# Latent attention: GpSimd rotates queries, normalises half the keys and forms two lower weight parts, and the projections stand one step sooner

### What does this kernel compute?

```python
kv = (rms_norm(kv_lat, kv_norm_g) @ w_kv_up).reshape(b, n, MLA_HEADS, MLA_NOPE + MLA_V)   # 16 heads, 64 + 64
k_nope = rms_norm(kv[..., :MLA_NOPE], kn_nope_g)
v = kv[..., MLA_NOPE:]
k_pe = rms_norm(k_pe, kn_rope_g)
k_pe = apply_axial_rope(k_pe, cos, sin)                                                    # own tokens only
q = (rms_norm(q_lat, q_norm_g) @ w_q_up).reshape(b, n, MLA_HEADS, MLA_NOPE + MLA_ROPE)     # 16 heads, 64 + 32
q_nope = rms_norm(q[..., :MLA_NOPE], qn_nope_g)
q_pe = rms_norm(q[..., MLA_NOPE:], qn_rope_g)
q_pe = apply_axial_rope(q_pe, cos[:, None, :], sin[:, None, :])

s = (jnp.einsum('bqhd,bkhd->bhqk', q_nope, k_nope)
     + jnp.einsum('bqhr,bkr->bhqk', q_pe, k_pe))
p = jax.nn.softmax(s.astype(jnp.float32) * scale, axis=-1).astype(v.dtype)
o = jnp.einsum('bhqk,bkhd->bqhd', p, v)
```

### Which lines change?

GpSimd gets three tasks in every group: it rotates the queries' rope part, multiplies the two later key tiles with their reciprocal roots, and (for the query weights of the third and fourth group) makes `w_lo`. VectorE applies the query gains straight from PSUM, while ScalarE squares the same bank, where before ScalarE copied it and squared the copy. The projections are moved: step 0 has both query projections, steps 1 to 4 one each of keys and values; sums, splits and squares stand a step or more earlier too. The spreading of the second half's sums moves from the end of a group to behind the turning of the next group's queries. Ahead of the first group, the split of the second query chunk is put between the other work, and each half of the queries is normalised and turned by itself.

```diff
@@ -452,13 +458,57 @@
...
+            def turned_queries(g, t):
+                def halves(ap, k):
+                    return ap.rearrange("p h (a k d) -> p h a k d", a=2, k=2)[:, :, :, k, :]
+                def tabs(name):
+                    return table(name, ROPE, j=ROPE * t).rearrange("p (o d) -> p o d", o=1)
+                src, tmp = qg[:, t, :, NOPE:QK], qr_t[:, t, :, :]
+                pool.wait_ge(q_gained, 2 * g + t + 1)
+                pool.tensor_tensor(halves(tmp, 0), halves(src, 1), halves(tabs("sinm"), 0).to_broadcast([P, GH, 2, 8]), ALU.mult)
+                chained(pool.tensor_tensor(halves(tmp, 1), halves(src, 0), halves(tabs("sinm"), 1).to_broadcast([P, GH, 2, 8]), ALU.mult))
+                chained(pool.tensor_tensor(src, src, tabs("cosm").to_broadcast([P, GH, ROPE]), ALU.mult))
+                pool.tensor_tensor(src, src, tmp, ALU.add).then_inc(q_rotated, 1)
+            def late_keys(g):
+                pool.wait_ge(keys_recip, g + 1)
+                for tt in range(NT, 2 * NT):
+                    k = kg[:, tt, :, 0:NOPE]
+                    rstd = stat[:, GQ + NT * GH + GH * tt:GQ + NT * GH + GH * tt + GH].rearrange("p (a o) -> p a o", o=1)
+                    pool.tensor_tensor(k, k, rstd.to_broadcast([P, GH, NOPE]), ALU.mult).then_inc(late_keys_ready, 1)
+            def query_weights_low(g):
+                c = STREAM.index(("mla_q", g, WQ, False))
+                k = WEIGHT_AT.index(c)
+                pool.wait_ge(lo_ready, 2 * k)
+                for half, (first, end) in enumerate(halves_of(WQ)):
+                    part = slice(first, end)
+                    pool.wait_ge(hi_ready, 2 * k + 1 + half)
+                    pool.tensor_tensor(w_lo[:, k % 2, part], raw[:, c % 2, part], w_hi[:, k % 2, part].bitcast(f32),
+                                       ALU.subtract).then_inc(lo_ready, 1)
+            late_keys(0)
+            for t in range(NT):
+                turned_queries(0, t)
+            for g in range(1, MH // GH):
+                for t in range(NT):
+                    turned_queries(g, t)
+                if g + 1 < MH // GH:
+                    query_weights_low(g + 1)
+                late_keys(g)
...
@@ -904,6 +955,10 @@
...
                 te.wait_ge(gemm_read, n.at("unit", 2))
+                taken = sum(k < NT for k in projected[:-1])
+                projected.append(j)
+                if taken:
+                    te.wait_ge(q_gained, taken)
                 b = bank[2 + j % 2]
...
@@ -945,18 +1000,24 @@
...
                 for tt in range(2 * NT):
+                    if tt < NT:
+                        te.wait_ge(qk_ready, n.step("qk"))
+                    else:
+                        te.wait_ge(late_keys_ready, NT * g + tt - NT + 1)
+                    turn([kg[:, tt, h, :] for h in range(GH)])
+                for t in range(NT):
                     te.wait_ge(qk_ready, n.step("qk"))
-                    turn([kg[:, tt, h, :] for h in range(GH)])
-                te.wait_ge(qk_ready, n.step("qk"))
-                for t in range(NT):
                     turn([qg[:, t, h, :] for h in range(GH)])
+                if g:
+                    spread_sums(g - 1, 1, mod_ps)
                 te.wait_ge(tr_read, n.at("tr"))
...
                 for u in range(8):
-                    if following and u < 6:
-                        project(u)
+                    if following:
+                        for j in ((0, 1), (2,), (3,), (4,), (5,), (), (), ())[u]:
+                            project(j)
                     te.wait_ge(probs_ready, 8 + n.step("probs"))
...
@@ -971,7 +1032,8 @@
...
                         spread_sums(g, 0, sums_of[0])
-                spread_sums(g, 1, sums_of[1])
+                if not following:
+                    spread_sums(g, 1, sums_of[1])
                 mla_values(g, 3, values_of[1], trs[7])
...
@@ -1408,21 +1471,19 @@
...
                 if j < NT:
-                    act.activation(qg[:, j, :, :].rearrange("p h d -> p (h d)"), b[:, 0:GH * QK], ACT.Copy).then_inc(gemm_read, 1)
+                    act.wait_ge(gsum_ready, n.at("gsum"))
+                    act.activation(sq[:, j * GH * QK:(j + 1) * GH * QK], b[:, 0:GH * QK], ACT.Square).then_inc(gemm_read, 1)
                 else:
...
-            def squares(queries):
+            def key_squares():
                 act.wait_ge(gemm_read, n.at("unit"))
...
                     act.wait_ge(gsum_ready, n.at("gsum"))
-                if queries:
-                    act.activation(sq[:, 0:NT * GH * QK], qg[:, :, :, :].rearrange("p t h d -> p (t h d)"), ACT.Square).then_inc(sq_ready, 1)
-                else:
-                    act.activation(sq[:, :].rearrange("p (a d) -> p a d", d=NOPE), kg[:, :, :, 0:NOPE].rearrange("p t h d -> p (t h) d"),
-                                   ACT.Square).then_inc(sq_ready, 1)
+                act.activation(sq[:, :].rearrange("p (a d) -> p a d", d=NOPE), kg[:, :, :, 0:NOPE].rearrange("p t h d -> p (t h) d"),
+                               ACT.Square).then_inc(sq_ready, 1)
                 n.step("gsum")
...
@@ -1450,8 +1511,8 @@
...
                                    ACT.Copy).then_inc(tr_read, 1)
-                if g == 0:
-                    first_query_roots()
+                    if g == 0 and tt == 1:
+                        first_query_roots()
                 for t in range(NT):
...
@@ -1468,20 +1529,21 @@
...
                         spread_copy(g, 2 * g, mod_ps, slice(0, SEQ))
+                    if u == 1 and following:
+                        take(1, g + 1)
+                        n.step("gsum")
                     if g and u == 1:
...
                         spread_copy(g + 1, 2 * g + 1, mod_ps, slice(0, P))
-                    if following and u < 6:
-                        if u == NT and g:
+                    for j in ((0,), (), (2, 3), (4,), (5,), (), (), ())[u] if following else ():
+                        if j == NT and g:
                             act.wait_ge(pv_done, 8 + 4 * g)
-                        take(u, g + 1)
-                        if u == 1:
-                            squares(True)
-                        if u == 3:
+                        take(j, g + 1)
+                        if j == 3:
                             split(width)
-                        if u == 5:
-                            squares(False)
+                        if j == 5:
+                            key_squares()
                 if following:
...
@@ -1496,19 +1558,20 @@
...
             n.step("unit", 4)
-            squares(False)
+            key_squares()
+            split(WQ, halves=(0,))
             act.wait_ge(gsum_ready, n.at("gsum"))
             part_roots(8, 24, NOPE)
-            for t in range(NT):
-                take(t, 0)
-            squares(True)
+            take(0, 0)
+            split(WQ, halves=(1,))
+            take(1, 0)
+            n.step("gsum", 2)
...
                 part_roots(24, 32, ROPE)
-                split(WQ)
...
@@ -2060,61 +2125,49 @@
...
-            def halves(ap, k):
-                return ap.rearrange("p h (a k d) -> p h a k d", a=2, k=2)[:, :, :, k, :]
-            def rotate(src, tmp, t, heads):
...
             QH, KH = NT * GH, 2 * NT * GH
-            qf = qg[:, :, :, :].rearrange("p t h d -> p (t h) d")
             def of_heads(first, heads):
...
-            def query_sums():
...
-            def query_gains():
...
-            def query_rotation():
-                for t in range(NT):
-                    last = rotate(qg[:, t, :, NOPE:QK], qr_t[:, t, :, :], t, GH)
-                chained(last)
+            def query_gains(t):
+                ve.wait_ge(gemm_read, n.step("unit"))
+                new = bank[2 + t][:, 0:GH * QK].rearrange("p (h d) -> p h d", h=GH)
+                ve.tensor_tensor(qg[:, t, :, 0:NOPE], new[:, :, 0:NOPE],
+                                 row("kn_nope", NOPE).rearrange("p (o d) -> p o d", o=1).to_broadcast([P, GH, NOPE]), ALU.mult)
+                ve.tensor_tensor(qg[:, t, :, NOPE:QK], new[:, :, NOPE:QK],
+                                 row("qn_rope", ROPE).rearrange("p (o d) -> p o d", o=1).to_broadcast([P, GH, ROPE]),
+                                 ALU.mult).then_inc(q_gained, 1)
+            def query_sums(first, end):
+                sf = sq[:, 0:QH * QK].rearrange("p (a d) -> p a d", d=QK)[:, first:end, :]
+                ve.tensor_reduce(stat[:, GQ + first:GQ + end], sf[:, :, 0:NOPE], AX.X, ALU.add)
+                ve.tensor_reduce(stat[:, GQ + QH + KH + first:GQ + QH + KH + end], sf[:, :, NOPE:QK], AX.X, ALU.add).then_inc(gsum_ready, 1)
...
-            def normalise():
+            def normalise_keys():
+                for tt in range(NT):
+                    k = kg[:, tt, :, 0:NOPE]
+                    ve.tensor_tensor(k, k, of_heads(QH + GH * tt, GH).to_broadcast([P, GH, NOPE]), ALU.mult).then_inc(qk_ready, 1)
+            def normalise_queries(g):
```

(113 more changed lines are left out.)

### What does the profiler show before the change?

How to read it: one execution, slowest core, us unless ns; L and a number is a source line. 1 busy time by engine, 2 the same in 40 slices (tenths; PEclk the granted TensorE clock), 3 DMA queues, 4 the chain that set the end, 5 groups by cost and what they waited for, 6 DMA issues and landing times.

```text
span 1417.7 us, 16585 instructions
## 1 busy us (share of the span) xinstructions
PE 1327.6 (94%) x6816; PEld 1065.0 (75%) x6816; DVE 838.3 (59%) x1170; ACT 553.0 (39%) x737; POOL 6.5 (0%) x20
## 2 busy tenths in 40 slices
PE   6999879999899999999999999999978878799998
PEld 5877658888777787867777777787866556688887
DVE  5665666668664455662525262527766676667777
ACT  5354354454421222422222222224545555554542
POOL 0000000000000000000000000000000000000000
PEclk9999989999999999999999999999989999899999
DMA  8436375544645532264545444322211130445541
GB/s 325 181 119 252 119 282 186 190 159 180 235 149 208 208 119 90 97 245 163 196 160 190 166 177 180 119 82 70 83 64 36 73 120 13 166 141 205 187 178 60
DMA packets 23926, 218.79 MB, mean 154 GB/s; under 512 B 3120, under 2 KB 8240, under 8 KB 10672
## 3 DMA queue, kind: packets, MB, share of 16 engines
q1 hardware_dynamic: 21472, 209.67, 40.1%
q10 hardware_dynamic: 1520, 4.98, 0.9%
q0 software_dynamic: 864, 3.15, 0.6%
HBM read 216.74 MB, written 1.05 MB: 154 GB/s over the span
## 4 chain that ended last, share of the span: by engine, by line
PE 73%; DVE 14%; ACT 6%; issue 4%; DMA 2%; SPq 0%; DVEq 0%; ACTq 0%
PE bank L503 18%; PE bank L505 17%; PE bank L504 17%; PE bank L515 7%; DVE w_lo L1569 5%; PE bank L516 4%; ACT w_hi L1069 3%; PE mod_ps L552 3%; PE turned L531 2%; PE bank L920 2%; DVE scaled L1610 2%; DVE gated L1924 1%; PE small L928 1%; DMA raw<-in_w_branch 1%; DVE h L1831 1%
## 5 line engine op out<-in xcount | busy, mean ns | idle before, releaser
L1569 DVE TENSOR_TENSOR w_lo<-raw,w_hi 128x2048 fp32r<-128x2048 f32 (+4 forms) x168 | 338.0, 2053 | 84.8 <-ACT w_hi L1069 84.8
L1069 ACT ACTIVATE w_hi<-raw 128x2048 fp32r<-128x2048 f32 (+4 forms) x168 | 280.1, 1715 | 206.5 <-PE bank L505 169.0
L503 PE MATMUL bank<-act_parts,w_hi 128*128 128x512 f32 (+1 forms) x600 | 225.1, 375 | 1.8 <-DVE act_parts L1594 1.8
L515 PE MATMUL bank<-act_parts,w_hi 128*128 128x512 f32 x608 | 216.6, 400 | 6.7 <-DVE act_parts L1594 4.2
L504 PE MATMUL bank<-act_parts,w_hi 128*128 128x512 f32 (+1 forms) x600 | 221.8, 370 | 0.0
L505 PE MATMUL bank<-act_parts,w_lo 128*128 128x512 f32 (+1 forms) x600 | 221.6, 369 | 0.0
L516 PE MATMUL bank<-act_parts,w_lo 128*128 128x256 f32 x608 | 171.4, 282 | 0.0
L503 PE MATMUL bank<-w_hi,h_hi 128*128 128x512 f32 x392 | 155.3, 396 | 7.0 <-DVE h_lo L1846 3.6
L504 PE MATMUL bank<-w_lo,h_hi 128*128 128x512 f32 x392 | 153.4, 391 | 0.0
L505 PE MATMUL bank<-w_hi,h_lo 128*128 128x512 f32 x392 | 153.2, 391 | 0.0
L515 PEld LDWEIGHTS bank<-act_parts,w_hi 128*128 128x128 f32 x608 | 115.5, 190 | 35.1 <-DVE act_parts L1594 4.6
(11 more groups left out here) (262 smaller groups left out, 1650.2 us busy)
## 6 DMA issues: line engine op xcount, KB each, us to landing
raw<-in_ffn SPq DMA_DIRECT2D x35, 2048.0 KB, 7.9
raw<-in_mlp SPq DMA_DIRECT2D x24, 2048.0 KB, 7.8
raw<-in_mod_gate SPq DMA_DIRECT2D x7, 2048.0 KB, 8.0
raw<-in_conv_in SPq DMA_DIRECT2D x8, 1536.0 KB, 7.3
raw<-in_w_gates SPq DMA_DIRECT2D x4, 2048.0 KB, 8.2
raw<-in_w_branch SPq DMA_DIRECT2D x4, 2048.0 KB, 7.9
raw<-in_mla_q SPq DMA_DIRECT2D x4, 1152.0 KB, 5.2
raw<-in_w_out SPq DMA_DIRECT2D x2, 2048.0 KB, 8.3
```

The source lines that it names most:

```text
L503: te.matmul(dst, sh, mh, start=(j == 0), stop=False)
L515: te.matmul(b[:, :].rearrange("p (a t) -> p a t", a=2), sh, act_parts[:, :, 0, j, :], start=(j == 0), stop=False)
L1069: act.activation(w_hi[:, s, part], raw[:, at % 2, part], ACT.Copy).then_inc(hi_ready, 1)
L1569: ve.tensor_tensor(w_lo[:, s, part], raw[:, at % 2, part], w_hi[:, s, part].bitcast(f32), ALU.subtract).then_inc(lo_ready, 1)
```

### How fast was the old version?

| | |
|---|---|
| median of 3 runs | 1421.31 us (1418.82 to 1421.77) |
| profiled execution: own time, span | 1419.54 us, 1417.7 us |
| TensorE (PE) busy | 1327.6 us, 94% |
| VectorE (DVE) busy | 838.3 us, 59% |
| ScalarE (ACT) busy | 553.0 us, 39% |
| GpSimd (POOL) busy | 6.5 us in 20 instructions |
| mean granted TensorE clock | 0.98 of full speed |
| latent attention from the last query projections before the first group to the last group's values | about 1034 to 1195 us of the span |

### What did the forecast say?

The prediction took TensorE's waits at the passages and before the first group as the bound, with ScalarE then setting the keys. It summed 9.5 + 2.5 - 1 = 11 us, so 1421.3 - 11 = 1410 us, range 1403.5 to 1416.

### Faster or slower?

Run time went down by 1.4%.

| | before | after |
|---|---|---|
| median | 1421.54 us (4 runs, 1418.82 to 1423.31) | 1399.67 us (4 runs, 1398.41 to 1401.77) |
| profiled execution: own time, span | 1419.54, 1417.7 us | 1398.41, 1396.6 us |
| TensorE busy | 1327.6 us | 1318.1 us |
| VectorE busy | 838.3 us | 828.5 us |
| GpSimd busy | 6.5 us | 35.9 us |

The ratio is 0.9856, with a 95% interval of 0.9836 to 0.9876: faster by 1.4%, some 21 us. The forecast was 1410 us, from 1403.5 to 1416; the kernel gained about twice what the sum gave.

The account below looks back on a forecast made before the run.

Parts of the forecast that it names:

- the sum: Whole change: 9.5 us at the passages plus 2.5 before the first group, less 1 for steps 5 to 7: 11 us.
- 3.5 us off each of two passages and 2.5 off the third: Passages between head groups: 9.5 us saved in all; the third gains less because VectorE keeps its wide split there.
- What sets the keys at a passage: At the first passage: ScalarE's last exponential, table load (1.28 us) and roots (about 0.5) set the keys, starting near 1082 to 1083.
- The lead-in: Before the first group: gains and rotation no longer stand in one row, taking 2.5 us off the 3.8 us wait.
- Removing the diagonal wait alone would bring little: At the passages: removing only TensorE's 8.7 us diagonal waits gains little, since the same VectorE queue makes the next keys.
- The loss of 1 us for steps without a projection: Steps 5 to 7: losing a projection that filled TensorE's waits for softmax costs about 1 us in all.
- Taking work off VectorE: VectorE's queue at the passages: weights (in two of three) and rotation leave it, so the next keys start sooner.
- GpSimd's prices: GpSimd's tasks: two late keys take at most 1.9 us, a chunk of weights at most 8.3 us.
- The feared way to slower: GpSimd and VectorE hold each other up, each passage grows 2 to 3 us net: about 1427 us; slower given 0.05.

### Why was the prediction wrong?

The direction was right, and so was the mechanism that was priced, a shorter queue at VectorE; the size was not: 11 us were forecast and about 21 measured. The gain has two causes. The larger is that VectorE's queue is short when TensorE comes to the joint between two head groups (the passage), and that the next group's projections stand sooner: 13.5 of the 22.1 us by which the changed stretch shrank in the traces. The other, 8.6 us, is TensorE's clock, which had fallen behind the old waits and now stays up. It is the main cause of what the forecast missed.

**The step that failed is the sum.** It took "3.5 us off each of two passages and 2.5 off the third", plus 2.5 ahead of the first group (the lead-in) and less 1 for steps left without a projection, and so priced only time in which TensorE waits. It had no term for what follows a wait. In the kernel before, the granted clock was 0.78 in the lead-in, 0.87 over the steps of group 1 and 0.71 in its passage; afterwards it is 1.00 in all three. With filler matmuls, whose results nobody reads, put into the old waits and all else as before, the clock was 1.00 there and the kernel took 1411.19 us against 1419.08 (ratio 0.9952, 0.9935 to 0.9969); in its trace lead-in and groups 1 to 3 shrank from 133.7 to 125.1 us. The changed kernel has 111.6. So of 22.1 us in the traces 8.6 are the clock; by the measured ratio it is 7 (4 to 9) of 20.5. The rest, 13.5 us in the traces, is what the sum was about, and there 11 was 2.5 short. (In group 3 a part of these 13.5 may be clock too, as said below.)

In the kernel before, two-microsecond windows read a granted clock of 0.50 from 1048 to 1056 and 1.00 at 1058, and only windows in which it changes read a value between. The Trainium skill, "TensorE: Matmul & The Clock Gate", Part 1, says that the gate knows just two rates, half and full (1.2 and 2.4 GHz), chosen by how busy TensorE has lately been; the traces agree with the two rates.

**The passages.** The filler run had a clock of 1.00 over groups 1 and 2 and took 37.64 us for each, the changed kernel 33.95 and 33.96: 3.7 us less, where 3.5 was forecast. That is near by luck. It holds 1.0 us of the sooner projections, which the forecast booked as a loss, so the shorter queue and the rest come to 2.7. For group 3 it is 41.68 against 37.85, or 3.8 us, but the filler run had a clock of 0.96 there and the changed kernel 1.00. By estimate from these two figures up to 1.7 of the 3.8 are clock too (0.04 of 41.68 us), so the forecast of 2.5 for the third passage can be neither confirmed nor refuted.

**What sets the keys at a passage** was said to be ScalarE: the last exponential, the table load, the roots. The forecast put the first keys 0.8 to 1.8 us behind the start of the table load, which is hardly more than the load (1.28) and the roots (0.5) themselves. Measured were 4.57 us before and 2.60 after. The roots ended at 1075.34 and the keys started at 1076.14, behind a last copy and the reciprocal in VectorE's own queue, so that queue still had the last word.

**The lead-in.** The forecast took 2.5 us off; measured were 3.1, of which 0.8 are the clock by the filler run (8.93 to 8.13 us) and 2.3 the shorter chain (8.13 to 5.87). The number was near, and the wait did shrink: the one for the first queries was 3.8 us and is 1.4 in two parts.

**"Removing the diagonal wait alone would bring little"** held. With the spreading deferred in the old kernel and nothing else, the ratio was 0.9996 (0.9982 to 1.0011), and the wait for the diagonal turned into one for the next copy in the same queue, 11.5 us in four.

**The loss of 1 us for steps without a projection** had the wrong sign. With the projections back at their old steps and all else changed, the traces show 1.0 us more in each of groups 1 and 2, and 0.3 in group 3, where the clock differs too: moving them forward gained about 2 us. TensorE's waits for the exponentials, 9.0 us in the kernel before and 4.2 after, are 8.4 us with the projections back.

**Taking work off VectorE** was credited too much to GpSimd. With all three tasks back on VectorE, in the new order, the kernel took 1402.18 us (ratio 0.9887, 0.9867 to 0.9907) against 0.9856 (0.9836 to 0.9876) for the whole change. The trace, of the slowest of its four executions, has 5.4 us more, of which 2.5 go with a clock that fell in group 1, 1.1 are a longer lead-in, and 0.7 in each of groups 1 and 2 are the lower parts of the weights, as they are with these alone back on VectorE (34.67 us a group). In group 2, at full clock, rotation and late keys on GpSimd bring nothing (34.65 us). Most of the gain is thus the new order, in which sums, rotation and splits stand in earlier steps. How it divides among the single moves (the earlier steps for each, gains read straight from PSUM, squares without a copy, the split weights of the lead-in) was not tried.

**GpSimd's prices** held: two late keys at 1.60 us, under the bound of 1.9, and a chunk's lower part at 5.3 us, under 8.3. The feared way to slower, GpSimd and VectorE holding each other up, is real but small: at a passage two of VectorE's products took 0.42 us longer each, which used up what two key tiles fewer had saved, and no passage grew.

### What carries over to other kernels?

Where TensorE waits two to three microseconds at a joint, read the granted clock of the stretch behind it before adding up the wait: here the clock was worth a third to two fifths of the whole gain. Filler matmuls in a wait are a cheap test, which separates the clock from the wait. Before two edits are compared by one stretch, compare its clock in both traces; a stretch at 0.91 against one at 1.00 says little of the edit. And a wait that ends in a queue of another engine did not go away when the waiting instruction was moved: it moved along. In this case it went by an earlier place for the work in the same queue, and a second engine added little.

### What did the runs show of the hardware?

- The clock fell behind waits of 3.81 us (the first queries before), 2.83 us (the first passage before) and 2.19 us (the first queries, with all tasks on VectorE), and was back only some 6 to 9 us after TensorE had started again: 0.50 until 1056 in the kernel before, where it had started again at 1047.87. Yet in the kernel before a wait of 2.34 us in group 3 passed at 1.00, while the same wait of 2.34 us in the filler run did not (0.57 from 1144 to 1148). And at one and the same place of group 3, a wait of 2.16 us passed at 1.00 in the changed kernel, and one of 2.17 us did not with the spreading put back at the end of its own group (0.66 from 1142 to 1152). The length of one wait does not decide it. The wait of 2.34 us in the kernel before, and the windows around it; then those of the changed kernel:

```profile
1153.45 0.66 PE L531 MATMUL turned<-tab,pr 128*128 128x128 f32 x4 [2.34 <-ACT pr L1466]
...
1150.00:1152.00 2.00, 1.11 (x5) 0.56 (x3) 1.55 (x4) 2.00 (x2) 0.00 (x0) 1.00 0.00 0
1152.00:1154.00 2.00, 0.55 (x5) 0.55 (x6) 0.00 (x0) 2.00 (x6) 0.00 (x0) 1.00 0.01 4
...
1138.00:1142.00 4.00, 2.84 (x23) 1.55 (x22) 4.00 (x4) 1.45 (x3) 0.00 (x0) 1.00 0.14 25
1142.00:1146.00 4.00, 2.81 (x32) 2.11 (x32) 3.90 (x9) 2.20 (x5) 0.00 (x0) 1.00 0.92 340
```

- A product of two SBUF tensors on VectorE took up to 0.835 us beside one on GpSimd, against 0.418 alone for the same 128x256, while GpSimd's took 0.79 to 0.85 (beside VectorE each time; alone they were not measured at this size). The Trainium skill, "SBUF — State Buffer", section "SBUF: two separate sides", says that such an instruction of VectorE and one of GpSimd that reads SBUF take a shared port pair in turn, for a whole instruction, not by shares of bandwidth. The trace agrees at the passage: of VectorE's four products of 128x256 there two took 0.42 us and two 0.83, and none a time between. Giving GpSimd half of four such products thus saved VectorE no time.
